# Local attention with dense chunks in quarters and a written order; memory's attention on unscaled queries

## The edit

Local attention: the order of the units' parts is a written list, `SWA_PLAN`, in which each `None` is a step of the side work. `moving_pe` can give a chunk of 24 matmuls in four quarters of 6 (two k-tiles of one row tile each), and `wq2` and `wo_1` use it. The third unit's parts come before the turn of the second half of the queries and before the fourth unit's scores.

Memory's attention: the queries are turned as they come from the product; the gain, a row by feature before, is a column by partition and is applied when the turned queries leave PSUM. The first half is turned after the third chunk. The reciprocal norm of a query goes into the exponential's scale, and its product with the maximum into the bias. The probabilities are divided by their sum before they are turned, and the value product takes the values as the fixed side, so that its result comes out turned; the output's division and its 16 transposes are gone. The two loads of the gain rows are gone.

```diff
# moving_pe
+            if quarters:
+                for tt in range(2):
+                    part((0, 1), [tt])
+                    yield
+                    m = part((2, 3), [tt])
+                    if tt == 0:
+                        if full:
+                            m.then_inc(*c.tick((S, name, "mm", turn, 0)))
+                        yield
+                m.then_inc(*c.tick(("used", i), *([(S, name, "mm", turn, 1)] if full else []), sem="used"))
+            elif early:
...
# cross_pe
         self.raw_turn_pe(t, c, S, before, free[4:])
         n_lo = self.turned(S, "n")
-        for _ in self.moving_pe(t, c, S, wq, D, D, n_lo, [free[0:2], free[2:4]], turned=True):
-            pass
-        for n in range(2):
+
+        def heads(n):
             self.heads_pe(t, c, S, ("h", n), lambda tt, i: q[tt][:, (4 * n + i) * 128:(4 * n + i + 1) * 128], 4, 128,
-                          [(S, "qn", n, tt) for tt in range(2)], (4, 5),
-                          self.heads(S, ("h", 0), 4) if n else n_lo[0:2])
-        hs = self.heads(S, ("h", 1), 4)
-        ready = self.heads(S, ("h", 0), 4) + hs
-        run(self.attention_pe(t, c, S, self.cross_units(), ready,
-                              [[(S, wq, "ev", n, tt) for tt in range(2)] for n in range(2)] + [hs, n_lo[2:4]],
-                              att[0:2], att[2:4]))
-        pt = [(S, "pt", 1, 0), (S, "pt", 1, 1)]
-        self.turn_pe(t, c, S, "o", lambda tt: o[tt], 8, (S, "o", 1), pt + [(S, "o", 1)] * 2)
+                          [(S, wq, "ev", n, tt) for tt in range(2)], (4 + 2 * n, 5 + 2 * n), n_lo[2 * n:2 * n + 2])
+        for i, _ in enumerate(self.moving_pe(t, c, S, wq, D, D, n_lo, [free[0:2], free[2:4]], turned=True)):
+            if i == 2:
+                heads(0)
+        heads(1)
+        for tt in range(2):
+            for h in range(4):
+                for w in c.need([(S, wq, "ev", tt, x) for x in range(2)], self.heads(S, ("h", h // 2), 4)):
+                    t.wait_ge(*w)
+                for n in range(2):
+                    i = 2 * h + n
+                    m = t.matmul(self.bank[PAIRS[tt][h // 2]][:, h % 2 * 256:h % 2 * 256 + 256],
+                                 qT[:, i * T + tt * 128:i * T + tt * 128 + 128], self.memk[:, i * T:(i + 1) * T],
+                                 start=(n == 0), stop=(n == 1))
+            m.then_inc(*c.tick((S, "scores", tt)))
+        for tt in range(2):
+            for n in range(2):
+                for w in c.need((S, "prob", tt, n), self.heads(S, ("h", tt), 4)):
+                    t.wait_ge(*w)
+                for x in range(4):
+                    m = t.transpose(self.bank[4 + 2 * tt + n][:, x * 128:(x + 1) * 128],
+                                    P[tt][:, (4 * n + x) * 128:(4 * n + x + 1) * 128], self.ident)
+                m.then_inc(*c.tick((S, "pT", tt, n)))
+        for tt in range(2):
+            for h in range(4):
+                for w in c.need((S, "pt", tt, h // 2), (S, "pt", h // 2, h % 2)):
+                    t.wait_ge(*w)
+                for d in range(2):
+                    for k in range(2):
+                        m = t.matmul(self.bank[4 + h][:, d * T + tt * 128:d * T + tt * 128 + 128],
+                                     self.memv[k][:, h * 256 + d * 128:h * 256 + d * 128 + 128],
+                                     pt[tt][:, (2 * h + k) * 128:(2 * h + k + 1) * 128], start=(k == 0), stop=(k == 1))
+                m.then_inc(*c.tick((S, "o", "tp", h)))
...
# cross_act
+        def heads(n):
+            for w in c.need((S, ("h", n), "tp", 0)):
+                a.wait_ge(*w)
+            for i in range(2):
+                a.activation(qT[:, (4 * n + i) * T:(4 * n + i + 1) * T], self.bank[4 + 2 * n][:, i * T:(i + 1) * T], ACT.Copy,
+                             scale=self.vec(f"xqn{l}", i)).then_inc(*c.tick((S, ("h", n), "ev", 0)))
         for i, (turn, n0, w, full) in enumerate(self.pieces(c, wq, D, D)):
             self.split_act(a, c)
             if full:
...
                         *c.tick((S, wq, "ev", turn, tt)))
             if i == 1:
                 norm(0)
+            if i == 2:
+                heads(0)
+        heads(1)
         norm(1)
-        for n in range(2):
-            self.heads_act(a, c, S, ("h", n), 4, 128, qT[:, n * 4 * T:(n + 1) * 4 * T], (4, 5))
-        run(self.attention_act(a, c, S, self.cross_units(), att[0:2], att[2:4]))
+        for tt in range(2):
+            m, s, b = self.cross_st(tt)
+            for h in range(4):
+                at = self.cross_at(h // 2, tt) + 2 + h % 2
+                for w in c.need((S, "bias", tt)):
+                    a.wait_ge(*w)
+                a.activation(P[tt][:, h * 256:(h + 1) * 256], self.bank[PAIRS[tt][h // 2]][:, h % 2 * 256:h % 2 * 256 + 256],
+                             ACT.Exp, bias=b[:, h:h + 1], scale=self.st[:, at:at + 1],
+                             accum_out=s[:, h:h + 1]).then_inc(*c.tick((S, "exp", tt)))
+        for tt in range(2):
+            for w in c.need((S, "pT", tt, 0)):
+                a.wait_ge(*w)
+            a.activation(pt[tt][:, 0:512], self.bank[4 + 2 * tt][:, :], ACT.Copy).then_inc(*c.tick((S, "pt", tt, 0)))
         self.turn_act(a, c, S, "o", 8)
...
# cross_dve
-                self.rms_dve(v, c, S, ("q", n, tt), 2, 256, 1e-6, 96 + 8 * n + 32 * tt)
-
-        def scaled(n):
-            for tt in range(2):
-                self.head_scaled(v, c, S, ("q", n, tt), q[tt][:, n * 512:(n + 1) * 512], 2, 256, self.row("xat", "qn"),
-                                 96 + 8 * n + 32 * tt, (S, "rows"), (S, "qn", n, tt))
+                self.rms_dve(v, c, S, ("q", n, tt), 2, 1, 256 * 1e-6, self.cross_at(n, tt))
+
+        def heads(n):
+            for w in c.need((S, ("h", n), "tp", 1)):
+                v.wait_ge(*w)
+            for i in range(2):
+                v.tensor_scalar(qT[:, (4 * n + 2 + i) * T:(4 * n + 3 + i) * T], self.bank[5 + 2 * n][:, i * T:(i + 1) * T],
+                                self.vec(f"xqn{l}", i), None, ALU.mult).then_inc(*c.tick((S, ("h", n), "ev", 1)))
         for i, _ in enumerate(self.pieces(c, wq, D, D)):
             self.split_dve(v, c)
             if i == 1:
                 norm(0)
             if i == 2:
-                scaled(0)
+                heads(0)
+        heads(1)
         norm(1)
-        self.heads_dve(v, c, S, ("h", 0), 4, 128, qT[:, 0:4 * T], (4, 5))
-        scaled(1)
-        self.heads_dve(v, c, S, ("h", 1), 4, 128, qT[:, 4 * T:8 * T], (4, 5))
-        run(self.attention_dve(v, c, S, self.cross_units(), att[2:4]))
+        for tt in range(2):
+            m, s, b = self.cross_st(tt)
+            for n in range(2):
+                for w in c.need((S, "scores", tt)):
+                    v.wait_ge(*w)
+                v.tensor_reduce(m[:, 2 * n:2 * n + 2], r3(self.bank[PAIRS[tt][n]][:, :], 256), AXX, ALU.max).then_inc(*c.tick())
+            for w in c.need(c.last, [(S, ("q", n, tt), "r") for n in range(2)]):
+                v.wait_ge(*w)
+            r = r3(self.st[:, self.cross_at(0, tt):self.cross_at(0, tt) + 16], 8)[:, :, 2:4]
+            v.scalar_tensor_tensor(r3(b, 2), r3(m, 2), -1.0, r, ALU.mult, ALU.mult).then_inc(*c.tick((S, "bias", tt)))
+        for tt in range(2):
+            m, s, b = self.cross_st(tt)
+            for w in c.need((S, "exp", tt)):
+                v.wait_ge(*w)
+            v.reciprocal(s, s).then_inc(*c.tick())
+            for n in range(2):
+                p = r3(P[tt][:, n * 512:(n + 1) * 512], 256)
+                for w in c.need(c.last if n == 0 else None):
+                    v.wait_ge(*w)
+                v.tensor_tensor(p, p, bc(s[:, 2 * n:2 * n + 2], 2, 256), ALU.mult).then_inc(*c.tick((S, "prob", tt, n)))
+        for tt in range(2):
+            for w in c.need((S, "pT", tt, 1)):
+                v.wait_ge(*w)
+            v.tensor_copy(pt[tt][:, 512:1024], self.bank[5 + 2 * tt][:, :]).then_inc(*c.tick((S, "pt", tt, 1)))
         self.turn_dve(v, c, S, "o", 8)
...
# swa_pe and its plan
-    SWA_BESIDE = (3, 6, 9, 12, 20, 22, 25)
+
+    SWA_PLAN = [(0, 0), (0, 1), (1, 0), (0, 2), (1, 1), None, None, (0, 3), (1, 2), None, (0, 4), (1, 3), None, (1, 4),
+                (2, 0), None, (2, 1), None, (2, 2), (2, 3), None, (2, 4),
+                (3, 0), (3, 1), None, (4, 0), (3, 2), (4, 1), None, None, (3, 3), (4, 2), None, (3, 4), None,
+                (5, 0), (4, 3), (5, 1), None, None, (4, 4), (5, 2), (5, 3), None, (5, 4), None]
+    SWA_ORDER, SWA_BESIDE = placed(SWA_PLAN)
 
-        wq2 = self.moving_pe(t, c, S, "wq2", D, 512, n_lo, [n_lo[2:4]], pairs=two)
-        next(wq2)
+        wq2 = self.moving_pe(t, c, S, "wq2", D, 512, n_lo, [n_lo[2:4]], pairs=two, quarters=True)
+        for _ in range(4):
...
-            yield from self.moving_pe(t, c, S, "wo_1", 512, D, o1, [o1], pairs=two)
-        mixed(self.attention_pe(t, c, S, self.swa_units(), None, [ev("wkv", 0), ev("wq1", 0), q0], att[0:2], att[2:4], lean=True),
```

(84 more changed lines are left out.)

## The computation

```python
def swa_sink_attention(h, wqkv, bqkv, qnorm, knorm, sinks, wo, bo):
    qkv = h @ wqkv + bqkv
    q, k, v = jnp.split(qkv, [ATTN_HEADS * HD, (ATTN_HEADS + KVH) * HD], axis=-1)
    q = rms_norm_2(q.reshape(bsz, T, KVH, G, HD), qnorm)
    k = rms_norm_2(k.reshape(bsz, T, KVH, HD), knorm)
    ...
    p = jax.nn.softmax(jnp.concatenate([s, sink], axis=-1), axis=-1)[..., :-1]
    o = jnp.einsum('bnhgqk,bnkhd->bnqhgd', p.astype(h.dtype), vv)
    return o.reshape(bsz, T, ATTN_HEADS * HD) @ wo + bo

def memory_cross_attention(h, mem_k, mem_v, wq, qnorm, wo):
    q = rms_norm_2((h @ wq).reshape(bsz, T, MEM_HEADS, MEM_HEAD_DIM), qnorm)
    s = jnp.einsum('bthd,bmhd->bhtm', q, mem_k).astype(jnp.float32) * (MEM_HEAD_DIM ** -0.5)
    p = jax.nn.softmax(s, axis=-1).astype(h.dtype)
    o = jnp.einsum('bhtm,bmhd->bthd', p, mem_v)
    return o.reshape(bsz, T, D_MODEL) @ wo
```

## The kernel as it stood

| | us |
|---|---|
| median of 3 executions | 2365.58 (2356.44 to 2367.91) |
| profiled execution, its own time | 2356.46 |
| span of the profiled execution | 2354.6 |
| TensorE busy (matmuls) | 2172.9, 92% |
| VectorE busy | 1528.8, 65% |
| ScalarE busy | 1233.8, 52% |

### Its profile

How to read it: one execution, slowest core, us unless ns; L and a number is a source line. 1 busy time by engine, 2 the same in 40 slices (tenths; PEclk the granted TensorE clock), 3 DMA queues, 4 the chain that set the end, 5 groups by cost and what they waited for, 6 DMA issues and landing times.

```text
span 2354.6 us, 32253 instructions
## 1 busy us (share of the span) xinstructions
PE 2172.9 (92%) x12158; PEld 1880.8 (80%) x12158; DVE 1528.8 (65%) x2118; ACT 1233.8 (52%) x1950; POOL 69.8 (3%) x76
## 2 busy tenths in 40 slices
PE   7987999979887999989999988899999998888999
PEld 5766888867676778868998977689989997777998
DVE  6456999986548989986555657555555556455554
ACT  4443787854534877754444653444444445344443
POOL 0001000000001000000000001000000001000000
PEclk9997999999897999999999999999999999689999
DMA  6122999983223999964555533245545554133553
GB/s 231 61 76 89 332 363 355 364 308 96 83 88 129 362 330 359 353 241 165 195 189 190 171 115 115 102 143 187 186 166 180 184 190 164 36 110 105 182 186 119
DMA packets 124501, 447.11 MB, mean 190 GB/s; under 512 B 14352, under 2 KB 15760, under 8 KB 123408
## 3 DMA queue, kind: packets, MB, share of 16 engines
q1 hardware_dynamic: 124336, 444.94, 54.3%
HBM read 443.83 MB, written 1.05 MB: 189 GB/s over the span
## 4 chain that ended last, share of the span: by engine, by line
PE 49%; DVE 4%; ACT 1%; issue 1%; POOL 0%; DMA 0%; POOLq 0%; DVEq 0%; SPq 0%; ACTq 0%
PE bank L629 8%; PE bank L630 8%; PE bank L631 8%; PE bank L597 4%; PE bank L599 4%; PE bank L598 4%; PE bank L1035 3%; PE bank L1036 3%; PE bank L1037 3%; PE bank L899 1%; PE bank L2338 1%; PE bank L2471 1%; DVE lo L560 0%; ACT scr L772 0%; DMA scr<-in_alibi 0%
## 5 line engine op out<-in xcount | busy, mean ns | idle before, releaser
L560 DVE TENSOR_TENSOR lo<-stage,hi 128x1024 fp32r<-128x1024 f32 (+1 forms) x834 | 976.3, 1207 | 275.6 <-ACT hi L548 247.8
L548 ACT ACTIVATE hi<-stage 128x1024 fp32r<-128x1024 f32 (+1 forms) x834 | 843.4, 1044 | 289.0 <-PE bank L599 95.9
L629 PE MATMUL bank<-thi,hi 128*128 128x256 f32 x1504 | 428.8, 285 | 5.9 <-DVE tlo L705 3.9
L630 PE MATMUL bank<-tlo,hi 128*128 128x256 f32 x1504 | 427.7, 284 | 0.0
L631 PE MATMUL bank<-thi,lo 128*128 128x256 f32 x1504 | 427.6, 284 | 0.0
L629 PEld LDWEIGHTS bank<-thi,hi 128*128 128x128 f32 x1504 | 290.8, 193 | 9.0 <-issue 7.6
L630 PEld LDWEIGHTS bank<-tlo,hi 128*128 128x128 f32 x1504 | 291.0, 193 | 1.4
L631 PEld LDWEIGHTS bank<-thi,lo 128*128 128x128 f32 x1504 | 290.8, 193 | 0.0
L597 PE MATMUL bank<-hi,thi 128*128 128x512 f32 (+3 forms) x656 | 258.7, 394 | 24.0 <-DVE tlo L700 8.5
L599 PE MATMUL bank<-hi,tlo 128*128 128x512 f32 (+3 forms) x656 | 252.9, 386 | 0.0
L598 PE MATMUL bank<-lo,thi 128*128 128x512 f32 (+3 forms) x656 | 252.7, 385 | 0.0
(11 more groups left out here) (337 smaller groups left out, 2837.7 us busy)
## 6 DMA issues: line engine op xcount, KB each, us to landing
stage<-in_exp SPq DMA_DIRECT2D x384, 512.0 KB, 5.8
stage<-in_ffn SPq DMA_DIRECT2D x264, 512.0 KB, 4.7
stage<-in_wi_a SPq DMA_DIRECT2D x16, 512.0 KB, 7.4
stage<-in_wi_b SPq DMA_DIRECT2D x16, 512.0 KB, 4.5
stage<-in_mem_wkv SPq DMA_DIRECT2D x16, 512.0 KB, 6.2
stage<-in_xwq SPq DMA_DIRECT2D x16, 512.0 KB, 4.7
stage<-in_xwo SPq DMA_DIRECT2D x16, 512.0 KB, 4.7
stage<-in_ssd_xbc SPq DMA_DIRECT2D x12, 512.0 KB, 5.0
```

The costliest lines, as they stand in the source:

```text
L548: a.activation(self.hi[i % NR][:, x:y], self.stage[(2 * i + p) % (2 * NS)][:, :y - x], ACT.Copy).then_inc(*c.tick(("hi", i, p), sem="hi"))
L560: v.tensor_tensor(self.lo[i % NR][:, x:y], self.stage[(2 * i + p) % (2 * NS)][:, :y - x], self.hi[i % NR][:, x:y].bitcast(F32), ALU.subtra ...
L629: t.matmul(out, hi[:, ws], self.thi[:, xs], start=(k == 0), stop=False)
L630: t.matmul(out, hi[:, ws], self.tlo[:, xs], start=False, stop=False)
```

## Forecast, written ahead of the run

TensorE was taken as the busy engine, waiting for VectorE and ScalarE chains and then running at a lower clock. Memory's attention 14 us plus local attention 8 us made 22 us off 2365.6: 2343 us, range 2325 to 2357.

## Timing with the edit

Run time went down by 1.5%.

The changed kernel takes 2330.1 us (median of 4 executions, 2323.29 to 2341.39) against 2366.74 us for the kernel before (4 executions, 2356.44 to 2368.92). The ratio is 0.985, 95% interval 0.982 to 0.9881: 1.5% faster, 36.6 us by the medians. The profiled execution took 2323.29 us, its span is 2321.5 us. Both profiles are of the fastest of their kernel's four executions.

The account below looks back on a forecast made before the run.

Parts of the forecast that it names:

- the term for local attention: Local attention, once: quarters fill part of TensorE's waits and the fuller stretch gets more clock; net 8 us saved.
- The third unit's hole: Local attention: the third unit waits for its own exponentials with nothing beside it, costing perhaps 5 us.
- Memory's attention: Memory's attention, twice: raw queries turned and final transposes gone; 7 us saved a time, 14 in all.
- Ahead of the scores: Memory's attention: eviction, turn and gain evictions remain, 3 to 4 us in all; first turn moves; about 6 us saved.
- Behind the start of the scores: Memory's attention: final transposes and their multiplication go, four VectorE multiplications of 0.69 us each enter; 1 us gained.
- The way to slower: Third unit's idle stretch and memory's multiplications keep clock low through value products and dense quarters: 2372 us; slower by over 0.5%, 0.05.

## Afterwards

### Why the direction was right and the size too small

The kernel became 36.6 us faster (2366.74 to 2330.1 us); 22 us had been forecast, with a range of 2325 to 2357 us that holds the time. Two parts of like size make the outcome. In the traces memory's attention gives 7.9 and 10.0 us, mostly because its queries are now turned without waiting for their normalisation, and local attention gives 19.9 us, going from 130.49 to 110.58 us. The main cause in local attention, and of the part that the forecast did not have, is TensorE's granted clock: the same matmuls took 97.5 us instead of 114.8, 17.3 us less, as the clock went from 0.79 to 0.94, while idle time fell by 2.6 us. By total times the shares are less sharp: with the change to memory's attention alone the kernel took 2342.6 us, 23.5 us less than before, and the traces are of one execution each.

**The step that failed** is the term for local attention, forecast as 8 us net and measured as 19.9. The forecast named both parts, waits filled and more clock, and saw the mean clock of 0.59 in a window that was 82% busy, but it gave neither part a price, took 5 us off for a hole that it assumed at the third unit, and wrote 8 us without working it out. The trace of the kernel before allowed a price for the clock. There a stretch of 32.94 us ran at 0.55, and eight transposes took 1.91 us in it and 1.04 elsewhere, sixteen value products 3.65 us, against 1.97 at full clock in the changed kernel. By these ratios I estimate that such a stretch at full clock is more than 10 us shorter without a matmul less.

**The clock answers to work in the waits between the small matmuls.** This was shown by adding work: 30 dense matmuls put into the waits of the kernel before, their results unread, made its local attention 8.9 us shorter and the whole kernel faster (2358.4 against 2366.1 us on the same chip, ratio 0.9968, interval 0.9943 to 0.9993), with the clock at 1.00 over the 41.5 us from the first value products on. The change does the same with products that are needed anyway. The Trainium skill, page "TensorE: Matmul & The Clock Gate", section "A second HAM failure mode: psum-queue depth-cycling", tells of a kernel whose short idles between groups of matmuls let the clock go back and forth between its two levels, 1.2 and 2.4 GHz. This case's traces agree: in the kernel before, the clock fell behind a wait of 2.59 us and stood at 0.55 over the next 32.94 us, with waits of 0.9 to 2.1 us inside, came back to 1.00 for 16.4 us of dense chunks, and was at 0.53 over the 12.3 us behind a wait of 1.59 us. Whether it is the dense work that holds the clock up or the shorter waits was not separated when 30 matmuls were added; but with the third unit's wait filled, 92 small matmuls alone ran 9.5 us at 1.00.

**Quarters and order both count.** With the quarters taken back and the new order kept, the stage took 120.8 us, with the old order and the quarters kept 117.6 us. The old order lets TensorE wait 3.8 and 1.5 us around the turn of the second queries, because the products for these now end later, and half clock follows until the dense quarters. Between whole chunks and quarters 6.8 us were left when the third unit's wait was filled in both (113.9 and 107.2 us). Of the 10.2 us without that filling, 5.3 us lie behind the wait, where the same matmuls ran at the lower clock for 16.2 us with whole chunks and for about 4 us with quarters; in the other direction, the kernel with quarters had by chance lost 3.6 us ahead of its first scores. The totals of the kernels that undo only one of the two (2337.8 and 2343.8 us) overlap with each other and with that of the kernel with memory's attention alone, and this split rests on one trace of each.

**The third unit's hole** was forecast as perhaps 5 us and measured 4.07. Behind it the clock was low for about 4 us more. Filled with 12 unread dense matmuls, the stretch from the third unit's scores to the next dense product became 1.4 us shorter (16.84 to 15.42 us, one execution); with whole chunks in place of quarters it became 6.7 us shorter (22.17 to 15.42 us).

**Memory's attention** was forecast as 7 us a time and gave 7.9 and 10.0 us; with this part alone 17.7 us were saved outside local attention. Ahead of the scores the mechanism was as forecast: eviction, turn and gain evictions remain, and from the last query product to the first score they took 1.8 us instead of the 3 to 4 us estimated, against 9.9 us before; less the first turn of 1.0 us, which only moved, that is 7 us saved where 6 were forecast. Behind the start of the scores, 1 us was forecast from the final transposes that go and the multiplications that come, and the two places gave 0.9 and 2.9 us, but not by this mechanism: the 32 score products alone became 1.8 and 2.8 us shorter (8.84 and 9.83 to 7.07 us), because they no longer begin at half clock behind a wait of 6.02 us. What is left for the exchange, with the low clock behind its new waits, is a loss of 0.9 us and a gain of 0.2 us, so the match with the forecast 1 us is luck. TensorE does wait for the multiplications, 2.4 and 1.2 us a time; ahead of the first of them VectorE still has the second tile's maximum to do, 1.3 us.

**The way to slower** that was named, low clock through value products and dense quarters behind the third unit's hole and behind memory's multiplications, came in part and was outweighed. Behind the hole the clock was low for about 4 us; in memory's attention it stood at 0.52 over 5.8 us and 0.55 over 3.8 us, through the second transposes and the first value products. From the next dense quarter on, 25 us ran at 1.00.

### What to carry to other kernels

Price a sparse stretch by its granted clock first: busy time at half clock is time that can be got back without removing an instruction. Spread dense products among the transposes and small products, where the waits are, rather than in whole chunks (6.8 us here), and look for the longest remaining hole: filling one of 4.1 us with unread matmuls saved 6.7 us in one kernel and 1.4 us in another. When work is delayed in order to be spread, whatever depends on it has to move too, or a new wait undoes part of the gain. And when a part of the sum comes out as forecast, check that it did so by the mechanism that was forecast.

### What was not expected of the hardware

Being busy with small matmuls did not bring TensorE's clock back up. With whole chunks TensorE was busy 16.16 of the 16.20 us behind the third unit's wait, with transposes, score products of 64 partitions and value products of 64 columns, at a clock of 0.50. The same matmuls ran at 1.00 when that wait was filled. The changed kernel ran the same instructions behind the same wait of 4.07 us and was back at full clock after about 4 us. What decides between the two was not settled. And six added dense matmuls take 1.47 us from the first of them to the next product; behind them sixteen value products took 1.9 to 2.0 us, where the kernel before, without them, took 2.5 us in the first unit and 3.65 us in the next three.
